# GpSimd's series on the sample states starts only when tile 1's additions of the identity are done

## The chip, the cores and the metric

The kernel runs on one core of a Trainium2 chip. The metric is the device time of one execution in microseconds (us), as a median of several. Beside it there is one profiled execution, of which the trace tells when each instruction ran on TensorE (PE), VectorE (DVE), ScalarE (ACT), GpSimd (POOL) and on the queue of SyncE (SP), which issues DMAs.

## What is computed

One step of a decoder layer for a prompt of 512 rows and 8 sample rows, all in float32: a combined projection, RWKV-7 time mixing on one half of the columns, sliding-window attention on the other, an output projection, cross-attention to a memory, and a mixture of 32 experts. The change concerns the time mixing. For the prompt it is a recurrence over 512 tokens; for the samples it is one step from a given state:

```python
def step(S, inp):
    r_t, w_t, k_t, v_t, a_t, b_t = inp
    sa = jnp.einsum('bhij,bhj->bhi', S, a_t)
    S = S * w_t[:, :, None, :] + sa[..., None] * b_t[:, :, None, :] + v_t[..., None] * k_t[:, :, None, :]
    return S, jnp.einsum('bhij,bhj->bhi', S, r_t)
```

## The kernel before

The program of each engine is written out by hand, and the engines meet at semaphores. SBUF is one tensor, `arena`, cut into regions; PSUM is eight banks, `bank`, that go round in an order fixed by `bank_plan()`: a product may be written into a bank only when the product eight places earlier has been copied or added away.

The prompt's recurrence is done in chunks of 64 tokens, two to a tile of 128 rows, so there are four tiles (0 to 3). For each tile a triangular system is solved by doubling. TensorE forms products called AB and N0; VectorE puts them into SBUF (L2286, L2292); step X0 adds the identity to the first factor, in one instruction for four heads (L2300) and in two for the other four (L2303), which raise the semaphore `state_ready` (`s_st`) by two for each tile. TensorE's level 1 waits for it (`s_st` at least 2t + 2), and levels 1 to 5 each multiply (XM) and have VectorE add the product (L2309, L2313). Between a tile's levels, steps of the tile before it are woven in, in the order of the table `RECUR_ORDER`: U (L2325 multiplies the state by its decay, L2331 adds), S (L2336 adds to the state), and rq, the rotation of the attention's queries (L2253 times the sines, from PSUM; L2254 the query times the cosines, both in SBUF; L2256 the sum of the two). For tile 1 VectorE's order from the additions on is X0, U, level 1, S, rq, level 2, U, rq, level 3, S, rq.

The samples' step runs on GpSimd, which is otherwise idle there. The 8 samples' states are a region SS of 128 partitions by 32 rows by 64 columns, worked on in eight parts of 128 by 256. GpSimd multiplies the states by a (L859) and by the decay (L861); VectorE sums the former (L2245, step `sample` 0, behind tile 0's level 3 in the table) and raises `sample_sums_ready` (`s_ssa`). Then follows the second part of the series, four times eight instructions: the sums times b (L864), added to the states (L867), v times k (L870), added to the states (L873). The eight last raise `s_ss`; SP waits for it to write the states out, and VectorE, at `sample` 1 in tile 2, to multiply them by r (L2248) and sum (L2249). The next step in GpSimd's program is the gathering of rows for the experts.

Between two of GpSimd's parts the waits on its own chain are of this form:

```python
pool.wait_ge(s_ssa, 1)
for p in parts:
    tt(Stmp[:, p, :], along(1), across(ssa, p), ALU.mult).then_inc(s_pch, 1)
for n, p in enumerate(parts):
    pool.wait_ge(s_pch, 9 + n)
    tt(SS[:, p, :], SS[:, p, :], Stmp[:, p, :], ALU.add).then_inc(s_pch, 1)
```

Much earlier, in the front stage, GpSimd scales the normed operand by eight instructions of 128 by 520 (L834), while VectorE scales a projected chunk (L2071) and prepares a few columns (L2093).

Of the kernel before, what the change touches and what calls it, by code (L numbers as in the profile page):

```python
# [224 lines left out]
def small_kernel(nc, A, O):  # L225
    plan = bank_plan()
    place = {key: n for n, (key, _) in enumerate(plan)}
    rank, count = {}, {"v": 0, "a": 0}
    for key, e in plan:
# [3 lines left out]
    with ExitStack() as ctx:  # L233
        def sem(name):
            return ctx.enter_context(nc.semaphore(name))
# [256 lines left out]
        s_st = sem("state_ready")  # L492
# [110 lines left out]
        for key, s, _, _ in loads:  # L603
            cnt[s] += 16
            slot_of[key], loaded_at[key] = s, cnt[s]
# [13 lines left out]
        def _(sp):  # L619
# [11 lines left out]
            for t in range(1, TILES):  # L631
                sp.dma_start(x[:, t, :], A["x_prompt"][0, t * P:(t + 1) * P, :]).then_inc(s_x[t], 16)
            sp.dma_start(x[0:NS, 4, :], A["x_sample"][:, 0, :]).then_inc(s_x[4], 16)
            _, s, src, k = loads[0]
            sp.dma_start(weights(("w_in", 3))[:, :, 0:2 * P], src[:, :, 0:2 * P]).then_inc(s_wfirst, 16)
            sp.dma_start(weights(("w_in", 3))[:, :, 2 * P:], src[:, :, 2 * P:]).then_inc(s_w[s], 16)
# [183 lines left out]
        def _(pool):  # L820
# [31 lines left out]
            def along(i):  # L852
                return sv[:, i, :].unsqueeze(1).to_broadcast([P, 4, HD])

            def across(a, p):
                return a[:, p].unsqueeze(2).to_broadcast([P, 4, HD])
# [3 lines left out]
            for p in parts:  # L860
                tt(SS[:, p, :], SS[:, p, :], along(3), ALU.mult).then_inc(s_pch, 1)  # L861
            pool.wait_ge(s_ssa, 1)
            for p in parts:
                tt(Stmp[:, p, :], along(1), across(ssa, p), ALU.mult).then_inc(s_pch, 1)  # L864
            for n, p in enumerate(parts):
# [1825 lines left out]
```

## Time and profile before

| what | value |
|---|---|
| median of 3 runs | 768.24 us (766.04 to 768.33) |
| the profiled execution: its own time | 767.87 us |
| its span, from the first to the last instruction | 766.0 us |
| mean granted TensorE clock | 0.92 of full |
| TensorE busy with matmuls | 664.7 us, 87% of the span |
| VectorE busy | 366.6 us, 48% |
| ScalarE busy | 222.1 us, 29% |
| GpSimd busy | 99.8 us, 13% |
| chain that ended last, by engine | PE 74%, DVE 17%, issue 3%, DMA 3%, ACT 2% |

Times in the trace count from the start of the span. A busy share is a mean over all stages; what an engine waits for is read in the stage itself. The chain that ended last is followed back from the end of the program, at each step to what released the instruction. An instruction that has started and cannot go on counts as busy, so a stall within an instruction shows as a long instruction and not as a gap.

### The profile page before, as it was taken

To read this page: it belongs to the slowest core of one execution; us is meant where nothing else is said; L and a number is where in the kernel's file an instruction comes from. 1 tells how busy PE (TensorE), PEld (TensorE's weight loads), DVE (VectorE), ACT (ScalarE), POOL (GpSimd) and SP (SyncE) were. 2 spreads that over 40 slices of the span, in tenths; PEclk is the share of its full clock that TensorE was granted. 3 is DMA by queue.
4 is the path that set the end of the run, shared out by engine and by line. 5 is a ranking of instruction groups with operands and counts; after the bars stand their busy time and mean duration, and the time that the engine had idled before them with its cause. 6 is when DMAs were issued, how large, how long until landed. Compare 5 with 4: busy or idle time off the path is not lost.

```text
span 766.0 us, 16438 instructions
## 1 busy us (share of the span) xinstructions
PE 664.7 (87%) x7094; PEld 496.2 (65%) x7094; DVE 366.6 (48%) x739; ACT 222.1 (29%) x568; POOL 99.8 (13%) x130
## 2 busy tenths in 40 slices
PE   7999999999975798977899999999983399999923
PEld 6864887888865686867755447765543277777711
DVE  3420129996148779765552231555535722222217
ACT  4250104241433142357322011433311012222214
POOL 0040000000289100000000000000000134343210
PEclk9999999999999699996799999999995599999976
DMA  8833322000220100033023802023669389999635
GB/s 279 327 111 110 111 93 72 1 1 0 64 68 3 58 5 4 3 65 146 28 110 68 328 0 110 28 83 110 220 270 398 128 308 410 408 406 402 256 125 230
DMA packets 43533, 113.91 MB, mean 149 GB/s; under 512 B 10203, under 2 KB 14741, under 8 KB 42156
## 3 DMA queue, kind: packets, MB, share of 16 engines
q1 hardware_dynamic: 38004, 102.18, 36.2%
q0 software_dynamic: 4864, 8.53, 3.1%
q10 hardware_dynamic: 592, 2.13, 0.7%
q8 instruction: 57, 0.93, 0.5%
q14 instruction: 16, 0.13, 0.1%
HBM read 105.88 MB, written 16.24 MB: 159 GB/s over the span
## 4 chain that ended last, share of the span: by engine, by line
PE 74%; DVE 17%; issue 3%; DMA 3%; ACT 2%; SPq 0%; POOL 0%; POOLq 0%; DVEq 0%
PE bank L929 53%; PE bank L1651 8%; PE bank L933 6%; PE bank L1665 4%; PE bank L1637 3%; DVE arena L2300 1%; DVE arena L2120 1%; PE bank L1659 1%; DMA arena<-pair_d 1%; DVE arena L2179 1%; DVE arena L2618 1%; DMA arena<-in_x_prompt 1%; DMA arena<-hn_d,arena 1%; DVE arena L2286 1%; DMA pair_d<-arena 1%
## 5 line engine op out<-in xcount | busy, mean ns | idle before, releaser
L929 PE MATMUL bank<-arena 64*64 64x64 f32 (+13 forms) x5294 | 493.4, 297 | 65.9 <-DMA arena<-pair_d 12.0
L929 PEld LDWEIGHTS bank<-arena 64*64 64x64 f32 (+6 forms) x5294 | 360.1, 159 | 190.1 <-issue 119.6
L1651 PEld LDWEIGHTS bank<-arena 128*64 128x64 f32 x1024 | 58.4, 138 | 19.7 <-issue 19.7
L933 PE MATMUL bank<-arena 128*128 128x128 f32 (+4 forms) x392 | 55.7, 294 | 12.9 <-DMA arena<-in_tables 4.5
L885 POOL DMA_INDIRECT arena<-hn_d,arena x16 | 16.7, 1044 | 376.0 <-DVE arena L2557 354.2
L933 PEld LDWEIGHTS bank<-arena 128*128 128x128 f32 (+4 forms) x392 | 48.6, 161 | 24.1 <-issue 6.6
L1651 PE MATMUL bank<-arena 128*64 128x128 f32 x1024 | 63.4, 276 | 0.0
L2578 DVE TENSOR_TENSOR arena<-bank,arena 128x512 f32<-128x512 f32 x32 | 22.1, 692 | 54.3 <-PE bank L1637 54.3
L1756 ACT COPY arena<-bank 128x260 f32<-128x260 f32 x40 | 14.8, 375 | 101.9 <-PE bank L929 101.9
L889 POOL DMA_INDIRECT pair_d<-arena x32 | 31.8, 993 | 60.2 <-ACT arena L1986 53.2
L1665 PE MATMUL bank<-arena 128*64 128x512 f32 x128 | 34.5, 618 | 0.9 <-ACT arena L1982 0.9
L2396 DVE TENSOR_TENSOR arena<-arena,bank 128x512 f32<-128x512 f32 x14 | 9.6, 688 | 48.1 <-PE bank L929 48.1
L1986 ACT COPY arena<-bank 128x512 f32<-128x512 f32 x32 | 18.7, 585 | 45.3 <-PE bank L1665 45.3
L1922 ACT ACTIVATE arena<-arena 128x1024 f32<-128x1024 f32 (+1 forms) x10 | 10.6, 1056 | 69.0 <-DVE arena L2396 50.5
L2076 DVE COPY arena<-arena 128x9 f32<-128x9 f32 x14 | 2.4, 171 | 58.2 <-ACT arena L1756 57.9
L1637 PE MATMUL bank<-arena 128*128 128x128 f32 x128 | 23.7, 312 | 7.4 <-DMA arena<-hn_d,arena 7.3
L2589 DVE TENSOR_TENSOR arena<-arena,bank 128x64 f32<-128x64 f32 x32 | 7.1, 221 | 40.4 <-ACT arena L1980 40.4
L842 POOL TENSOR_TENSOR arena<-arena 128x256 f32<-128x256 f32 x8 | 4.9, 618 | 152.5 <-PE bank L929 152.5
L1637 PEld LDWEIGHTS bank<-arena 128*128 128x128 f32 x128 | 17.4, 197 | 9.9 <-issue 7.5
L1865 ACT COPY arena<-bank 128x256 f32<-128x256 f32 x32 | 10.3, 375 | 36.9 <-PE bank L929 36.9
L1982 ACT COPY arena<-bank 128x64 f32<-128x64 f32 x32 | 6.8, 212 | 42.7 <-PE bank L1659 42.7
L1831 ACT ACTIVATE arena<-arena 128x256 f32<-128x256 f32 (+2 forms) x33 | 15.4, 469 | 7.3 <-DVE arena L2183 7.2
(260 smaller groups left out, 573.2 us busy)
## 6 DMA issues: line engine op xcount, KB each, us to landing
arena<-in_w_exp_gate SPq DMA_DIRECT2D x32, 512.0 KB, 11.1
arena<-in_w_exp_up SPq DMA_DIRECT2D x32, 512.0 KB, 12.6
arena<-in_w_exp_down SPq DMA_DIRECT2D x32, 512.0 KB, 13.4
arena<-in_w_in SPq DMA_DIRECT2D x4, 2048.0 KB, 8.7
arena<-in_x_prompt SPq DMA_DIRECT2D x8, 512.0 KB, 5.9
arena<-in_w_out SPq DMA_DIRECT2D x2, 2048.0 KB, 8.3
arena<-in_cache_mem_k SPq DMA_DIRECT2D x8, 512.0 KB, 8.2
arena<-in_cache_mem_v SPq DMA_DIRECT2D x8, 512.0 KB, 3.7
```

The costliest lines, as they stand in the source:

```text
L885: pool.indirect_dma_start(dst, None, hn_d, bass.IndirectOffsetOnAxis(rows.bitcast(U32), 0), bounds_check=NT - 1, oob_is_err=False).then_in ...
L889: pool.indirect_dma_start(half_rows, bass.IndirectOffsetOnAxis(rows.bitcast(U32), 0), src, None, bounds_check=2 * PAIRS_E - 1, oob_is_err= ...
L929: last[0] = pe.matmul(out, lhsT, rhs, start=start, stop=stop, skip_group_check=True)
L933: last[0] = pe.transpose(out, in_, ident[0:n, 0:n])
L1637: ins = pe.transpose(bX[(2 * p + i) % 3][:, k * P:(k + 1) * P], xk[:, 4 * i + k, :], ident)
L1651: ins = pe.matmul(o[BS * g:BS * g + BS, 0:2 * BS].rearrange("p (a f) -> p a f", a=2), rows[:, k, :], w[:, 0:2, lo:lo + BS], start=k == 0, ...
L1665: ins = pe.matmul(bY[b % 2][BS * n:BS * n + BS, :], actT, wdn[b % NW][:, n * 512:(n + 1) * 512], start=True, stop=True, skip_group_check=True)
L1756: return act.copy(dst, o[:, 0:HALF])
L1831: ins = act.activation(sm[:, h, 0:W], sm[:, h, 0:W], ACT.Exp, bias=stat[0:rows, 8 + h:9 + h], accum_out=stat[0:rows, 16 + h:17 + h])
L1922: link(act.activation(junk[0:R, :], x[0:R, t, :], ACT.Square, accum_out=ms))
L1986: act.copy(yb[b % NB3], bY[b % 2][:, :]).then_inc(s_ay, 1)
L2578: tt(xTe[p % 2][:, 4 * i:4 * i + 4, :], bX[n % 3][:, :].rearrange("p (k n) -> p k n", k=4), g, ALU.mult) \
```

## The change

GpSimd's program gets one more wait, on `state_ready` at 4, which is reached when both X0 additions of tile 1 (the second of the four tiles) are done:

```diff
             for p in parts:
                 tt(SS[:, p, :], SS[:, p, :], along(3), ALU.mult).then_inc(s_pch, 1)
             pool.wait_ge(s_ssa, 1)
+            pool.wait_ge(s_st, 4)
             for p in parts:
                 tt(Stmp[:, p, :], along(1), across(ssa, p), ALU.mult).then_inc(s_pch, 1)
```

The lines behind the new one rise by one. No engine's order changes. On GpSimd, in the series on the sample states, this stood before, with the semaphores waited for in brackets:

```order
L859 TENSOR_TENSOR arena<-arena 128x256 x7
L861 TENSOR_TENSOR arena<-arena 128x256 x8
L864 TENSOR_TENSOR arena<-arena 128x256 [waits sample_sums_ready]
L864 TENSOR_TENSOR arena<-arena 128x256 x7
L867 TENSOR_TENSOR arena<-arena 128x256 [waits pool_chain] x8
```

and this stands there now:

```order
L859 TENSOR_TENSOR arena<-arena 128x256 x7
L861 TENSOR_TENSOR arena<-arena 128x256 x8
L865 TENSOR_TENSOR arena<-arena 128x256 [waits state_ready,sample_sums_ready]
L865 TENSOR_TENSOR arena<-arena 128x256 x7
L868 TENSOR_TENSOR arena<-arena 128x256 [waits pool_chain] x8
```

Nothing moved; the first instruction of the second part has a second condition. On VectorE, from tile 1's additions (L2301 and L2304 in the new file) to the next addition of a level's product, the new program has:

```order
L2301 TENSOR_TENSOR arena<-arena 128x256 [waits emptied_by_vector,emptied_by_scalar]
L2304 TENSOR_TENSOR arena<-arena 64x256 x2
L2326 TENSOR_TENSOR arena<-arena 128x256 [waits state_ready]
L2332 TENSOR_TENSOR arena<-bank,arena 64x4x64 [waits psum_full,vector_chain]
L2332 TENSOR_TENSOR arena<-bank,arena 64x4x64 [waits psum_full]
L2310 TENSOR_TENSOR arena<-arena,bank 128x256 [waits psum_full]
L2314 TENSOR_TENSOR arena<-arena,bank 64x256 [waits psum_full]
L2314 TENSOR_TENSOR arena<-arena,bank 64x256
L2337 TENSOR_TENSOR arena<-arena,bank 128x256 [waits psum_full]
L2254 TENSOR_TENSOR arena<-bank,arena 128x260 [waits psum_full]
L2255 TENSOR_TENSOR arena<-arena 128x260
L2257 TENSOR_TENSOR arena<-arena 128x260 [waits emptied_by_vector,vector_chain]
```

It is the order of before with the line numbers one higher; `arena` is SBUF and `bank` PSUM.

## Rows read from the trace of the kernel before

**Rows 1.** Timeline of VectorE, 228 to 260 us: start, us taken, engine, line, operation.
```profile
228.93 2.29 DVE L2245 TENSOR_REDUCE arena<-arena 128x32 f32<-128x2048 f32 x1
...
232.33 0.41 DVE L2309 TENSOR_TENSOR arena<-arena,bank 128x256 f32<-128x256 f32 x1
...
240.53 11.21 DVE L2300 TENSOR_TENSOR arena<-arena 128x256 f32<-128x256 f32 x1 [0.20 <-ACT arena L1865]
251.77 0.85 DVE L2303 TENSOR_TENSOR arena<-arena 64x256 f32<-64x256 f32 x2
252.66 0.42 DVE L2325 TENSOR_TENSOR arena<-arena 128x256 f32<-128x256 f32 x1
...
253.86 0.42 DVE L2309 TENSOR_TENSOR arena<-arena,bank 128x256 f32<-128x256 f32 x1
...
257.49 0.42 DVE L2254 TENSOR_TENSOR arena<-arena 128x260 f32<-128x260 f32 x1
257.94 0.43 DVE L2256 TENSOR_TENSOR arena<-arena 128x260 f32<-128x260 f32 x1
259.99 0.42 DVE L2309 TENSOR_TENSOR arena<-arena,bank 128x256 f32<-128x256 f32 x1 [1.62 <-PE bank L929]
```

**Rows 2.** Timeline of VectorE, tile 2's additions and the steps behind them.
```profile
278.27 0.43 DVE L2300 TENSOR_TENSOR arena<-arena 128x256 f32<-128x256 f32 x1 [0.20 <-ACT arena L1865]
278.73 0.85 DVE L2303 TENSOR_TENSOR arena<-arena 64x256 f32<-64x256 f32 x2
...
281.80 0.42 DVE L2309 TENSOR_TENSOR arena<-arena,bank 128x256 f32<-128x256 f32 x1 [0.62 <-PE bank L929]
...
292.32 0.43 DVE L2253 TENSOR_TENSOR arena<-bank,arena 128x260 f32<-128x260 f32 x1 [0.34 <-PE bank L929]
```

**Rows 3.** Timeline of GpSimd, the second part of the series on the states.
```profile
231.29 4.63 POOL L864 TENSOR_TENSOR arena<-arena 128x256 f32<-128x256 f32 x8 [3.23 <-DVE arena L2245]
235.88 5.53 POOL L867 TENSOR_TENSOR arena<-arena 128x256 f32<-128x256 f32 x8
241.36 4.64 POOL L870 TENSOR_TENSOR arena<-arena 128x256 f32<-128x256 f32 x8
245.95 5.50 POOL L873 TENSOR_TENSOR arena<-arena 128x256 f32<-128x256 f32 x8
```

**Rows 4.** Timeline of TensorE's matmuls around the gap; in brackets idle time and releaser.
```profile
243.02 1.61 PE L929 MATMUL bank<-arena 64*64 64x64 f32 x80
252.68 1.13 PE L929 MATMUL bank<-arena 64*64 64x64 f32 x32 [8.05 <-DVE arena L2303]
```

**Rows 5.** Windows: stretch, its us, busy us of each engine, granted clock, DMA.
```profile
244.70:247.50 2.80, 0.00 (x0) 0.00 (x0) 2.80 (x1) 0.73 (x3) 2.80 (x6) 1.00 0.00 0
247.60:252.60 5.00, 0.00 (x0) 0.00 (x0) 4.96 (x3) 0.00 (x0) 3.85 (x6) 0.50 0.06 26
252.70:261.20 8.50, 8.35 (x179) 7.24 (x180) 5.17 (x13) 1.29 (x4) 0.00 (x0) 0.50 0.26 105
261.30:268.00 6.70, 6.48 (x283) 5.69 (x284) 5.27 (x14) 2.10 (x7) 0.00 (x0) 1.00 0.02 5
```

**Rows 6.** GpSimd's L834 (durations in ns), and VectorE's timeline beside it.
```profile
L834 POOL TENSOR_TENSOR arena<-arena x8: 1095/1098/1562, 44.8 to 52.7; 128x520 f32<-128x520 f32 x8
...
38.14 0.70 DVE L2071 TENSOR_TENSOR arena<-arena 128x520 f32<-128x520 f32 x1 [1.94 <-ACT arena L1756]
45.23 1.23 DVE L2071 TENSOR_TENSOR arena<-arena 128x520 f32<-128x520 f32 x1 [6.39 <-ACT arena L1756]
...
49.69 0.94 DVE L2093 TENSOR_SCALAR arena<-arena 128x4 f32<-128x4 f32 x1
```

**Rows 7.** Timelines of VectorE, at 266 us, and of TensorE, 262.5 to 265.95 us.
```profile
265.98 0.43 DVE L2253 TENSOR_TENSOR arena<-bank,arena 128x260 f32<-128x260 f32 x1 [0.37 <-PE bank L929]
...
262.29 3.87 PE L929 MATMUL bank<-arena 64*64 64x64 f32 x152
```

**Rows 8.** Timelines of SP's queue and of VectorE: who needs the finished states.
```profile
251.48 0.35 SPq L689 DMA_DIRECT2D out_sample_wkv<-arena  x1
298.22 0.33 SPq L692 DMA_DIRECT2D ys_d<-arena  x1
...
293.58 2.29 DVE L2248 TENSOR_TENSOR arena<-arena 128x2048 f32<-128x2048 f32 x1
```

## The prediction

> **What bounds the kernel now.** I read the chain that ended last first, because it says which engine to follow: in this stretch it alternates between TensorE and VectorE, and its longest single VectorE piece is one instruction, line L2300, the addition of the identity to tile 1's first factor. The timeline of VectorE then shows it: 11.21 us from 240.53 us [rows 1], where the same addition for tile 2 takes 0.43 us and the two half additions behind it (L2303) 0.85 us together [rows 2]. The timeline of GpSimd shows what lies beside it: the second part of its series on the sample states, four times eight instructions from 231.29 us to 245.95 + 5.50 = 251.45 us [rows 3]. L2300 ends 0.28 us after that, and then all goes at its usual pace. So L2300 was not waiting for data; it stood until GpSimd had no instruction left. What sets it apart is that both its inputs lie in SBUF. In the same series L2309, which has one input in PSUM, took its usual 0.41 us [rows 1]. TensorE pays: it is idle for 8.05 us until L2303 lets it go on [rows 4], and its granted clock falls to half (1.2 GHz) in that idle time and stays there for the first 8.5 us of work after it [rows 5].
>
> **The change, part by part.** It removes no work and adds one condition: GpSimd's L864 (L865 in the new file) also waits until tile 1's additions are done. (Lines here are those of before; below the new one they rise by one.)
>
> *What is removed.* GpSimd is ready at 231.29 us and now sits until the additions end. L2300 starts at 240.53 us as before, takes 0.43 us, and L2303 0.85 us behind it, with 0.03 us between: done at 241.84 us in place of 252.62, 10.78 us earlier. TensorE had finished its earlier work at 243.02 + 1.61 = 244.63 us, so its next product starts there and not at 252.68: 8.05 us gained at this place.
>
> *What is moved.* GpSimd's 32 instructions span 251.45 - 231.29 = 20.16 us. The same row gives the start after a release: the sum L2245 ended at 231.22 us and GpSimd began 0.07 us later. VectorE's own next instruction, L2325 (the state times its decay, both inputs in SBUF), begins 0.04 us after the additions [rows 1]. So VectorE should come first by 0.03 us, and GpSimd's first instruction stands beside a 0.42 us L2325. The price of that is in the other place where both meet: of the eight L834 on GpSimd one took 1.562 us against 1.098, that is 0.46 us more, beside a VectorE instruction of 0.70 us [rows 6]; scaled to 0.42 us I take 0.28. The series then ends at 241.84 + 0.07 + 0.28 + 20.16 = 262.35 us.
>
> *What is late next.* Queued on VectorE behind L2325 are L2331, L2309, L2313, L2336, L2253, all with an input in PSUM, which pass. Then comes L2254, the query times its cosines, again with both inputs in SBUF. It began at 257.49 us; moved by 8.05 it arrives at 249.44 at the latest, and sooner if TensorE's clock stays up, in any case more than 10 us ahead of the series' end. If it stands as L2300 did, it ends 0.28 us after the series, at 262.63 us, where it ended at 257.91 before: 4.72 us later. The cover has gone from one stalled instruction to another, and the series now starts 10.9 us later, so its end does too.
>
> *What of that reaches the end.* L2256 (0.43 us) follows, then L2309 at 263.13 us. It began at 259.99 before, after 1.62 us of waiting for TensorE [rows 1]; TensorE's product for it will lie ready, so the delay shrinks to 3.1 us. TensorE cannot run far ahead meanwhile: its eight banks go round, and the next product of level 3 needs the bank that L2309 empties. Up to that place its work took from 252.68 to about 262 us before, nearly all at half the clock, so some 5 us at the full one: begun at 244.63 it is done near 250, and TensorE is idle from there to 263.6 us, longer than before. I expect the clock to fall again. From L2309 on VectorE was busy without a break until 265.61 us, then waited 0.37 us for TensorE and took L2253 at 265.98 [rows 7]. Lower bound: VectorE sets the pace and TensorE keeps up, so the 0.37 us go too: +2.75 us. Upper bound: the 3.87 us of matmuls up to that place [rows 7], which ran at the full clock, take twice that from 263.6 us: L2253 at 271.3, or +5.3 us. The clock came back 8.5 us after TensorE resumed [rows 5], which would be 272.1 us here, so I take a value near the upper end, **+4.7 us**.
>
> *What costs nothing.* SP's write of the new sample states is issued at 251.48 us and will be at 262.4; its next wait behind it ends at 298.22 us, and VectorE's product with the finished states (L2248) starts at 293.58 us [rows 8], so 31 us cover it. GpSimd's own 10.6 us of waiting hold nothing else: the next thing in its program waits for the routing, far behind.
>
> The sum is 767.87 + 4.7 = 772.6 us. The profiled execution (span 766.0) lies 0.4 us under the median of 768.24, less than the spread of the runs.
>
> **The rivals.**
> *The port is given away between two instructions.* In the front stage L2071 arrived at 45.23 us, inside GpSimd's burst of eight L834, and took 1.23 us against 0.70: it waited 0.53 us, for the first of eight and no longer; L2093, inside a later one, took 0.94 us in all and was through before the burst ended [rows 6]. If L2254 and its like are treated so, the stall is gone: 8.05 us, and TensorE's half clock with it. How much that is shows in the time between the first L2309 after the additions and the L2253 named above: 265.98 - 253.86 = 12.12 us in tile 1, 292.32 - 281.80 = 10.52 in tile 2 at the full clock [rows 1, 2, 7], so 1.6 us more. Against it stand eight VectorE instructions with two SBUF inputs within the series (L2325 twice, L2254 and L2256 three times) at about 0.4 us of waiting each, 3.2 us: 767.87 - 8.05 - 1.6 + 3.2 = 761.4 us. For it speak two arrivals out of two in the L834 burst; against it, that L2300 arrived within the seventh L867, met seventeen ends of instructions of this very series, and was let in at none before the last. The L834 are longer (1.1 us against 0.6 to 0.7) and handle 520 columns, not 256; I hold that for the difference. The Trainium skill ("SBUF — State Buffer", Who interferes with whom) says that a VectorE instruction with two SBUF inputs contends with a GpSimd one that reads SBUF, and that whichever starts first has the shared port for that whole instruction, the other blocking until it finishes. As to which instructions contend, rows 1 agree; by the rule as to how long, this rival would be the outcome, and rows 1 speak against that with 11.21 us. I give it 18%.
>
> *GpSimd is first after all.* The 0.03 us by which L2325 leads are small. If GpSimd's first instruction has the port before it, L2325 stands for all of the series, 241.91 + 20.16 + 0.28 = 262.35 us, where it ended at 253.08: +9.3 us, and what follows repeats the course of before behind a long idle time: 777.1 us. The starts in rows 1 and 3 speak against it; 12%.
>
> That the wait does nothing can be excluded: GpSimd is there at 231.22 us and the additions are not done before 241.84.
>
> **How the numbers follow.** The forecast case has 70%: 770.6 to 773.2 us by its two bounds, 769.5 to 774.5 with the spread of the runs. The other slow case has 12%, the fast one 18%. The range leaves out the fast case and reaches to the second slow one: 769.5 to 778. A measurement of this kernel tells about 0.3%, 2.3 us. The forecast case stays under that only near its lower bound, some 6 in 100; so slower 0.76, the same 0.06, faster 0.18. The likeliest is 772.6 us.
>
> **What would show it.** Right: in the new profile the addition to tile 1's first factor takes 0.43 us, GpSimd's series runs from about 242 to 262 us, and L2254's first instance takes 10 us or more and ends 0.3 us behind GpSimd; TensorE has its long gap behind it, and the granted clock is halved there. Wrong: L2254 takes under 1.5 us (the port changes hands, first rival), or L2325 takes about 20 us (second). If L2254 is long and the time still falls, the later delay was absorbed behind a wait I have not seen; the place to look is the stretch from 266 to 300 us.

## The result and the profile after

The change makes the kernel faster: 758.57 us, the median of four runs (757.49 to 759.70), against 767.74 us (766.04 to 768.33) for the kernel before on the same chip. The ratio is 0.9884, with a 95% interval of 0.9858 to 0.991. (Every ratio here leaves out executions that took over 1.5% more than the fastest one of their kernel.) The forecast said slower, 772.6 us, so its sign was wrong. What came is the first rival, whose time had been worked out as 761.4 us. The profiled execution took 757.56 us, with a span of 755.7 us and a mean granted clock of 0.929.

The timeline of VectorE after, for the stretch of [rows 1] (start, us taken, engine, line, operation, in brackets the idle time ahead and its releaser):

```profile
241.75 0.43 DVE L2301 TENSOR_TENSOR arena<-arena 128x256 f32<-128x256 f32 x1 [0.20 <-DVE arena L2319]
242.20 0.85 DVE L2304 TENSOR_TENSOR arena<-arena 64x256 f32<-64x256 f32 x2
243.09 0.42 DVE L2326 TENSOR_TENSOR arena<-arena 128x256 f32<-128x256 f32 x1
...
246.11 0.42 DVE L2310 TENSOR_TENSOR arena<-arena,bank 128x256 f32<-128x256 f32 x1 [0.62 <-PE bank L930]
...
248.12 0.87 DVE L2255 TENSOR_TENSOR arena<-arena 128x260 f32<-128x260 f32 x1
249.02 0.84 DVE L2257 TENSOR_TENSOR arena<-arena 128x260 f32<-128x260 f32 x1
250.10 0.42 DVE L2310 TENSOR_TENSOR arena<-arena,bank 128x256 f32<-128x256 f32 x1 [0.24 <-PE bank L930]
...
251.44 0.66 DVE L2326 TENSOR_TENSOR arena<-arena 128x256 f32<-128x256 f32 x1
...
253.74 0.84 DVE L2257 TENSOR_TENSOR arena<-arena 128x260 f32<-128x260 f32 x1
...
256.60 0.43 DVE L2254 TENSOR_TENSOR arena<-bank,arena 128x260 f32<-128x260 f32 x1 [0.23 <-PE bank L930]
256.94 0.69 DVE L2255 TENSOR_TENSOR arena<-arena 128x260 f32<-128x260 f32 x1
257.67 0.73 DVE L2257 TENSOR_TENSOR arena<-arena 128x260 f32<-128x260 f32 x1
...
263.18 0.42 DVE L2254 TENSOR_TENSOR arena<-bank,arena 128x260 f32<-128x260 f32 x1
263.51 1.05 DVE L2255 TENSOR_TENSOR arena<-arena 128x260 f32<-128x260 f32 x1
264.59 0.84 DVE L2257 TENSOR_TENSOR arena<-arena 128x260 f32<-128x260 f32 x1
...
269.43 0.43 DVE L2301 TENSOR_TENSOR arena<-arena 128x256 f32<-128x256 f32 x1 [0.20 <-ACT arena L1866]
```

The addition L2301 takes 0.43 us. The first L2255, of which the forecast said that it would stand for over 10 us, takes 0.87 us, and no single VectorE instruction beside the series takes more than 1.05 us. The timeline of GpSimd after, answering to [rows 3], shows that the series does lie beside all of that:

```profile
243.20 4.81 POOL L865 TENSOR_TENSOR arena<-arena 128x256 f32<-128x256 f32 x8 [13.92 <-DVE arena L2304]
247.96 6.33 POOL L868 TENSOR_TENSOR arena<-arena 128x256 f32<-128x256 f32 x8
254.25 5.20 POOL L871 TENSOR_TENSOR arena<-arena 128x256 f32<-128x256 f32 x8
259.40 5.74 POOL L874 TENSOR_TENSOR arena<-arena 128x256 f32<-128x256 f32 x8
```

It runs from 243.20 to 259.40 + 5.74 = 265.14 us, 21.94 us in place of 20.16. VectorE's instructions with two SBUF inputs are let in between GpSimd's, and each side pays some tenths. The Trainium skill ("SBUF — State Buffer", Summary: rules for kernel authors) says that when a VectorE instruction has two SBUF inputs and the GpSimd one reads SBUF, the second to issue blocks until the first has finished; the 0.66 to 1.05 us here, 0.24 to 0.63 us of them waiting, agree with that, the 11.21 us of [rows 1] do not.

TensorE's matmuls after, answering to [rows 4], and windows of the two stretches behind the additions, answering to [rows 5] (stretch, its us, busy us of PE, PEld, DVE, ACT and POOL, granted clock, DMA):

```profile
242.45 1.58 PE L934 MATMUL bank<-arena 128*128 128x128 f32 x12
243.96 5.01 PE L930 MATMUL bank<-arena 64*64 64x64 f32 x220
249.43 2.76 PE L930 MATMUL bank<-arena 64*64 64x64 f32 x104 [0.46 <-issue]
252.71 4.24 PE L930 MATMUL bank<-arena 64*64 64x64 f32 x148 [0.52 <-DVE arena L2332]
...
266.87 2.56 PE L930 MATMUL bank<-arena 64*64 64x64 f32 x128 [0.96 <-DVE arena L2314]
```

```profile
241.70:254.40 12.70, 11.61 (x427) 10.13 (x421) 10.20 (x22) 6.43 (x19) 11.20 (x17) 0.96 0.02 5
254.40:262.90 8.50, 8.22 (x263) 6.76 (x261) 7.70 (x16) 2.39 (x6) 8.50 (x14) 1.00 0.03 6
```

The gap of 8.05 us is gone; the longest left up to tile 2's additions is 0.96 us, behind the two waits of VectorE at 263.51 and 264.59 us. The clock, which was 0.50 for 8.5 us, is at 0.96 to 1.00, the level of 2.4 GHz. The chain that ended last now follows TensorE for 77% of the span (74% before) and VectorE for 15% (17%):

```profile
PE 77%; DVE 15%; issue 3%; DMA 3%; ACT 2%; SPq 0%; POOLq 0%; DVEq 0%; ACTq 0%
```

**Where the time came from.** From the start of tile 1's first addition to its first addition of a level's product it took 253.86 - 240.53 = 13.33 us before [rows 1] and 246.11 - 241.75 = 4.36 us after: 8.97 us less. From there to the sines of level 3 (L2253, now L2254) it took 12.12 us before and 256.60 - 246.11 = 10.49 us after: 1.63 us less, which I put down to the half clock (tile 2 took 10.52 us for the same at the full one). Together 10.60 us. The execution after came to the additions 1.22 us later than the one before, so the place is 9.38 us earlier in the span; tile 2's additions are 278.27 - 269.43 = 8.84 us earlier [rows 2], and the end of the span 10.3 us (766.0 to 755.7). The 0.54 us lost between the place and tile 2 lie behind VectorE's last two waits. From the sines at 263.18 us to tile 2's addition it took 6.25 us after; the same stretch before began here:

```profile
272.77 0.42 DVE L2253 TENSOR_TENSOR arena<-bank,arena 128x260 f32<-128x260 f32 x1
```

and took 278.27 - 272.77 = 5.50 us [rows 2], 0.75 us less; between the sines of level 3 and these, 0.21 us were gained. Behind tile 2 another 1.5 us are gained, which I did not follow; the medians differ by 9.17 us.

### The profile page after: what moved, and what is told of

Read it like the earlier page. It is cut to its first block, busy times and chain, and to the rows that moved or that the text cites. A ratio compares the mean times of both kernels' runs of the same rounds, so it can differ in the third digit from the quotient of the medians.

```text
span 755.7 us, 16439 instructions
## 1 busy us (share of the span) xinstructions
PE 661.8 (88%) x7094; PEld 492.0 (65%) x7094; DVE 359.1 (48%) x739; ACT 222.8 (29%) x568; POOL 101.7 (13%) x130
## 4 chain that ended last, share of the span: by engine, by line
PE 77%; DVE 15%; issue 3%; DMA 3%; ACT 2%; SPq 0%; POOLq 0%; DVEq 0%; ACTq 0%
PE bank L930 55%; PE bank L1652 8%; PE bank L934 6%; PE bank L1666 4%; PE bank L1638 3%; DVE arena L2121 1%; PE bank L1660 1%; DVE arena L2180 1%; DMA arena<-in_x_prompt 1%; DMA arena<-pair_d 1%; DMA arena<-hn_d,arena 1%; DVE arena L2207 1%; DVE arena L2314 1%; DMA pair_d<-arena 1%; ACT arena L1852 1%
## 5 line engine op out<-in xcount | busy, mean ns | idle before, releaser
L934 PE MATMUL bank<-arena 128*128 128x128 f32 (+4 forms) x392 | 54.7, 291 | 13.8 <-DMA arena<-in_tables 4.6
L934 PEld LDWEIGHTS bank<-arena 128*128 128x128 f32 (+4 forms) x392 | 47.8, 160 | 24.7 <-issue 6.5
L1866 ACT COPY arena<-bank 128x256 f32<-128x256 f32 x32 | 10.3, 375 | 25.8 <-PE bank L930 25.8
```

What stands on the lines that cost most here:

```text
L934: last[0] = pe.transpose(out, in_, ident[0:n, 0:n])
```

## The experiments

The forecast failed because one thing had been read from one instance: an instruction with two SBUF inputs that arrives in the series stands until the series ends. So the question is what makes L2300 stand for 17 ends of GpSimd's instructions when others are let in at the next end, or at the one after where they arrive in the last 0.08 us of an instruction. The theories, by the letters that the expectations use: **A**, the form of the addition (the repeated identity); **B**, the moment within GpSimd's instruction at which it arrives; **C**, the state of the port, a series that began alone being uninterruptible; **D**, the copy on VectorE just ahead of it; **E**, its two waits; **F**, its place in the program; **G**, the closeness of GpSimd's instructions after a long run in which nobody else had the port. E and F were never tried singly; e18 and e16 below answer them, since they leave both alone.

**e1, e2: the addition's inputs.** e1 reads an identity written out for four heads in place of the repeated one; e2 swaps the two inputs. Both against the kernel before.

```diff
-tt(Xi[:, 0:4, :], ABs[t % 2][:, 0:4, 1, :], idb, ALU.add).then_inc(s_st, 1)
+tt(Xi[:, 0:4, :], ABs[t % 2][:, 0:4, 1, :], wide_ident, ALU.add).then_inc(s_st, 1)
```

> The kernel before, without the added wait; only tile 1's (and every tile's) first addition takes its identity from a written-out copy of 128 by 256 in place of one block of 64 columns read four times. Theory A (that instruction's own form, a second input read with a repeat, is what keeps it out while GpSimd runs back to back): the addition takes under 1.5 us in place of 11.2, and the time falls to 757 to 761 us. Theory B (the moment of its arrival within a GpSimd instruction decides, not its form): the addition still takes 10 to 12 us and the time stays within 766 to 770 us.

```diff
-tt(Xi[:, 0:4, :], ABs[t % 2][:, 0:4, 1, :], idb, ALU.add).then_inc(s_st, 1)
+tt(Xi[:, 0:4, :], idb, ABs[t % 2][:, 0:4, 1, :], ALU.add).then_inc(s_st, 1)
```

> The kernel before with the two inputs of the first addition exchanged, so that the repeated identity is the first input and the strided factor the second. Theory A with the repeat in the second input as the cause: under 1.5 us, 757 to 761 us. Theory A with any repeat as the cause, or theory B: 10 to 12 us and 766 to 770 us.

Measured: the addition took 10.95 us in e1 and 10.94 us in e2 (769.48 and 769.16 us in all, the kernel before 766.98 beside them). Neither the repeated input nor its side is what keeps it out.

**e3, e4: the moment of arrival.** A small memset ahead of GpSimd's second part shifts the whole series against VectorE.

```diff
 pool.wait_ge(s_ssa, 1)
+pool.memset(arena[:, 52000:52064], 0.0)
```

> The kernel before with one GpSimd memset of 128 by 64 unused words ahead of the second part of its series, so that all 32 instructions run some 0.1 to 0.3 us later against VectorE's addition. Theory A: the addition still takes 10.9 to 11.6 us, ends 0.28 us behind the series, 766 to 770 us. Theory B: it is let in at the next instruction's end, under 1.5 us, and the time is 757 to 761 us.

```diff
 pool.wait_ge(s_ssa, 1)
+pool.memset(arena[:, 52000:52256], 0.0)
```

> As the run before, with a memset of 128 by 256, so a shift of some 0.3 to 0.6 us, about half to one whole GpSimd instruction. Theory A: still 11 us and more for the addition, 766 to 770 us. Theory B: under 1.5 us here, or in the run with the smaller shift, or in both, and 757 to 761 us there.

The timelines of e4, of GpSimd and of VectorE:

```profile
232.56 0.31 POOL L863 MEMSET arena<- 128x256 f32 x1 [2.55 <-DVE arena L2246]
...
247.51 5.49 POOL L874 TENSOR_TENSOR arena<-arena 128x256 f32<-128x256 f32 x8
```

```profile
241.81 11.47 DVE L2301 TENSOR_TENSOR arena<-arena 128x256 f32<-128x256 f32 x1 [0.20 <-ACT arena L1866]
```

The addition stood 11.47 us in e4, again to 0.28 us behind the series' end, and 10.22 us in e3 (769.82 and 768.71 us). Over the kernels so far it had arrived 0.11, 0.12, 0.16, 0.27 and 0.53 us into an instruction of GpSimd and stood each time. B falls.

**e5, e6: a plain instruction early in the series before, and the addition's form in the series after.** e5 gives VectorE one more sum of two SBUF tables, behind L2292, in the tenth of GpSimd's 32 instructions. e6, against the changed kernel, puts a copy of the addition into the series, where L2255 is let in.

```diff
+if t == 1:
+    tt(arena[:, 52000:52256], cosT[:, 0:256], sinT[:, 0:256], ALU.add)
```

> The kernel before with one more VectorE instruction, which writes words that nobody reads: the sum of two contiguous blocks of 128 by 256 in SBUF, at tile 1's N0, where VectorE waits anyway and GpSimd is in the middle of its second part. Theory A (the form of tile 1's addition keeps it out; now its factor, read in rows of 64 with a step of 256 words): this plain probe takes under 1.5 us, and the addition behind it still 10 to 12 us; 766 to 770 us. Theory C (the state of the port: a series that GpSimd has begun with nobody else at the port is not interrupted, whoever asks): the probe itself stands until the series ends, some 14 us, the addition behind it takes 0.43 us, and the time is 767 to 773 us.

```diff
+if t == 0 and n == 0:
+    tt(arena[:, 52000:52256].rearrange("p (h t) -> p h t", h=4), ABs[1][:, 0:4, 1, :],
+       chunk_ident.unsqueeze(1).to_broadcast([P, 4, CH]), ALU.add)
```

> The changed kernel with one more VectorE instruction of just the form of the addition (the same factor in rows of 64, the same repeated identity, written where nobody reads), ahead of the first product of the query with its cosines, so in the middle of GpSimd's series. Theory A: it stands until the series ends, 12 to 16 us, and the time rises to 767 to 773 us. Theory C: it is let in at the end of a GpSimd instruction, under 1.5 us, and the time stays at 757 to 761 us.

The timeline of VectorE in e5, the probe and the addition:

```profile
235.57 0.69 DVE L2295 TENSOR_TENSOR arena<-arena 128x256 f32<-128x256 f32 x1
...
239.48 0.42 DVE L2302 TENSOR_TENSOR arena<-arena 128x256 f32<-128x256 f32 x1 [0.20 <-ACT arena L1865]
```

This neither A nor C had expected: the probe was let in and took 0.69 us, though the series had begun alone, and so was everything behind it. The addition itself hit a free moment (0.42 us). One instruction that the program has no need of brought 759.69 us, beside 769.02 for the kernel before. In e6 the copied addition took 1.03 us, within what others there take (762.21 us in all). A falls, and C as it was put.

**e7, e8: an early probe, and the addition in four.** e7 gives VectorE a small instruction that is all but through when GpSimd begins; e8 splits the addition by heads.

```diff
 dve.tensor_reduce(ssa, Stmp, X, ALU.add).then_inc(s_ssa, 1)
+tt(arena[:, 52000:52064], cosT[:, 0:64], sinT[:, 0:64], ALU.add)
```

> The kernel before with one small VectorE sum of two SBUF blocks of 128 by 64, written where nobody reads, right behind the sum that releases GpSimd's second part, so that VectorE is at the port when that part begins. Theory A: tile 1's addition takes 10 to 12 us as before, 766 to 770 us. Theory C: with VectorE served once at the start, the addition is let in later, under 1.5 us, and the time is 757 to 761 us.

```diff
+for h in range(4):
+    ins = tt(Xi[:, h, :], ABs[t % 2][:, h, 1, :], chunk_ident, ALU.add)
+ins.then_inc(s_st, 1)
```

> The kernel before with the first addition as four instructions of 128 by 64, one for each head, with neither a step nor a repeat in any operand. Theory A: each is let in within 1.2 us, the four take 2 to 4 us in all in tile 1, and the time is 759 to 763 us. Theory C: the first stands for about 11 us, and the time is 767 to 771 us.

The addition took 11.37 us in e7 (768.9 us). In e8 the four quarters stand in one row of VectorE's timeline:

```profile
241.00 11.69 DVE L2301 TENSOR_TENSOR arena<-arena 128x64 f32<-128x64 f32 x4 [0.20 <-ACT arena L1865]
```

The first of them took 11.29 us and the others 0.21 us each (770.2 us): whatever comes first stands, however small. An instruction that is served as the series begins doesn't help.

**e9 to e13 and e15: the copy ahead (D).** Behind the failures of A to C I suspected L2318, the copy out of PSUM that VectorE runs just ahead of the addition. e9 makes it an addition of zeros; e10 puts a short sum, with one input in PSUM, between copy and addition; e13 makes it a product with 1. e11 and e12 put a copy ahead of the product with the cosines in the changed kernel, of 256 columns and of 64. e15 is e9 once more.

```diff
-dve.tensor_copy(Gt, o[:, :]).then_inc(evac["v"], 1)
+tt(Gt, o[:, :], zero_word.to_broadcast([P, 512]), ALU.add).then_inc(evac["v"], 1)
```

> The kernel before, without the added wait; the VectorE copy out of PSUM that stands right ahead of the addition is written as a sum with a word of zero that is read for every column, so no copy instruction stands there and the values are the same. Theory D (a copy as VectorE's last instruction before it leaves an instruction with two SBUF inputs standing until GpSimd pauses; behind any other it is let in at the next instruction's end): tile 1's addition takes under 1.5 us, 757 to 760 us. Theory E (it is the two waits, for ScalarE's and VectorE's own semaphores, right ahead of it): 10 to 12 us and 766 to 770 us.

```diff
-dve.tensor_copy(Gt, o[:, :]).then_inc(evac["v"], 1)
+dve.tensor_copy(Gt, o[:, :])
+tt(arena[:, 52000:52064], o[:, 0:64], cosT[:, 0:64], ALU.add).then_inc(evac["v"], 1)
```

> The kernel before with the copy kept and one small VectorE sum of 128 by 64 (one input in PSUM, written where nobody reads) between it and the addition. Theory D: the addition takes under 1.5 us, 757 to 761 us. Theory E: 10 to 12 us, 766 to 770 us. If a copy's effect outlasts an instruction that does not use the shared port, 10 to 12 us as well: then the run with the copy in the other place decides.

```diff
-tt(ropeT, o[:, 0:HALF], sinT[:, hs], ALU.mult).then_inc(evac["v"], 1)
+ins = tt(ropeT, o[:, 0:HALF], sinT[:, hs], ALU.mult)
+if t == 0 and n == 0:
+    ins = dve.tensor_copy(arena[:, 52000:52256], o[:, 0:256])
+ins.then_inc(evac["v"], 1)
```

> The changed kernel with a VectorE copy of 128 by 256 out of PSUM, written where nobody reads, right ahead of the first product of the query with its cosines, which is in the middle of GpSimd's series. Theory D: that product, 0.87 us in the changed kernel, now stands until the series ends, 10 to 15 us, and the time rises to 768 to 774 us, about what was predicted for the change. Theory E: it takes under 1.5 us and the time stays at 757 to 761 us.

In e12 the copy's line is `dve.tensor_copy(arena[:, 52000:52064], o[:, 0:64])`, so that the product arrives within an instruction of GpSimd and not at its end.

> The changed kernel with a copy of 128 by 64 out of PSUM right ahead of the first product of the query with its cosines. In the run with a copy of 128 by 256 that product began 0.59 us into a GpSimd instruction, in the short time in which none holds the port, and passed; with the shorter copy it begins about 0.2 us sooner, in the middle of an instruction. Theory D (behind a copy, an instruction with two SBUF inputs that finds the port taken stands until GpSimd pauses): 10 to 15 us for the product, 768 to 774 us. Theory F (the stall in the kernel before belongs to that place and not to the copy): under 1.5 us, 757 to 763 us.

```diff
-dve.tensor_copy(Gt, o[:, :]).then_inc(evac["v"], 1)
+ts(Gt, o[:, :], 1.0, None, ALU.mult).then_inc(evac["v"], 1)
```

> The kernel before with the copy ahead of the addition written as a product with the constant 1.0, an instruction with one input and a scalar. If the copy instruction alone leaves the addition standing: under 1.5 us for tile 1's addition, 757 to 763 us. If any instruction with a single input does so, and only a sum of two inputs does not: 10 to 12 us, 766 to 770 us.

> The kernel of the run without the copy once more, because its times lay apart, 757 to 768 us. Theory D: tile 1's addition under 1.5 us in the profiled execution again, times around 757 to 761 us. If the addition is let in by luck alone, some executions stand as before: then a profiled execution of 765 us or more shows the addition at over 10 us.

The addition in VectorE's timeline, first in e9 and then in e15, which is the same program:

```profile
241.54 0.77 DVE L2302 TENSOR_TENSOR arena<-arena 128x256 f32<-128x256 f32 x1 [0.20 <-ACT arena L1865]
```

```profile
240.48 10.51 DVE L2302 TENSOR_TENSOR arena<-arena 128x256 f32<-128x256 f32 x1 [0.20 <-DVE arena L2320]
```

e9 misled me. Its profiled execution let the addition in, and I took that for D; but of its four times (759.67, 765.04, 768.33, 756.95 us) only two were short, and e15 stood: 767.27 us, the median of ten, the shortest 764.64, ratio 0.9992 (0.9955 to 1.0029). The addition stood in e10 (11.38 us; 766.07 in all) and e13 (11.49 us; 769.28) too. e11 told nothing (the product arrived at an end, 0.43 us; 761.86). e12 did, by the copy and the product behind it:

```profile
248.94 0.21 DVE L2256 COPY arena<-bank 128x64 f32<-128x64 f32 x1
249.07 0.76 DVE L2258 TENSOR_TENSOR arena<-arena 128x260 f32<-128x260 f32 x1
```

The product came behind a copy, in the middle of an instruction of GpSimd, and was let in; it took 0.76 us (762.9 us in all). D falls: behind a copy an instruction can be let in (e12), and without the copy the addition can stand (e15). What e9 and e15 show beside that: one and the same program can go either way.

**e14: both.** The changed kernel with e9's edit.

> The changed kernel with the copy written as a sum as well. Theory D: both remedies aim at the same stall, so together they give no more than one: 756 to 761 us, additions of 0.43 us, no VectorE instruction over 1.5 us beside the series. If the wait gives something of its own (less contention at the additions), up to 2 us below the run without copy on the same chip.

758.32 us, ratio 0.9891 (0.984 to 0.9943): what the change alone gives.

**e16, e17, e18: closeness (G).** What stood and what was let in could now be sorted. In all executions that stood, VectorE's first instruction at the port came in the 15th, 16th or 17th of the part's instructions on end. Where at most nine of GpSimd's instructions had gone by since a pause of GpSimd, or since a VectorE instruction had been let in, it did not stand. e16 keeps the kernel before and makes each GpSimd instruction of the part wait for the one ahead; e17 gives VectorE a sum of 520 columns at the start, so that GpSimd's first instruction has to share; e18 adds one pause only, ahead of the ninth instruction: the first L867 waits for all eight L864 and not for the first.

```diff
-for p in parts:
+for n, p in enumerate(parts):
+    pool.wait_ge(s_pch, 8 + n)
     tt(Stmp[:, p, :], along(1), across(ssa, p), ALU.mult).then_inc(s_pch, 1)
...
-    pool.wait_ge(s_pch, 9 + n)
+    pool.wait_ge(s_pch, 16 + n)
```

> The kernel before, without the added wait; each GpSimd instruction of the second part waits until the one ahead of it is complete, so that they no longer run into each other (in the traces the next one starts 0.04 to 0.06 us before the end of the one ahead). Theory G (GpSimd's instructions follow so closely that after a long undisturbed run no moment is left in which the port is free, and an instruction that comes then stands until the series pauses): tile 1's addition takes under 1.5 us in every execution, the time is 756 to 761 us and no longer falls into two groups; the series is 2 to 5 us longer. If closeness has nothing to do with it: the addition 10 to 13 us, 766 to 772 us.

```diff
 dve.tensor_reduce(ssa, Stmp, X, ALU.add).then_inc(s_ssa, 1)
+tt(arena[:, 52000:52520], cosT, sinT, ALU.add)
```

> The kernel before with one VectorE sum of two SBUF blocks of 128 by 520, written where nobody reads, right behind the sum that releases GpSimd's second part: it holds the port as that part begins, as the decay product does in the changed kernel, and GpSimd's first instruction has to wait 0.2 to 0.6 us. Tile 1's addition then arrives fourteen instructions later, where in the changed kernel the longest time without VectorE at the port was eight. If what counts is that the series began behind VectorE: under 1.5 us, 757 to 761 us. Theory G, in which it is the length of the undisturbed run: 10 to 12 us in most executions, 766 to 770 us.

```diff
 for n, p in enumerate(parts):
-    pool.wait_ge(s_pch, 9 + n)
+    pool.wait_ge(s_pch, 16 if n == 0 else 9 + n)
```

> The kernel before with one pause in GpSimd's second part: the first of the additions behind the eight products waits for all eight. Tile 1's addition then arrives six or seven instructions after a pause. Theory G with the undisturbed run as the cause: under 1.5 us in most executions, 757 to 762 us. If a pause does not help but only being served does: 10 to 12 us, 766 to 770 us.

e17, the probe at the start and the addition:

```profile
232.22 0.69 DVE L2246 TENSOR_TENSOR arena<-arena 128x520 f32<-128x520 f32 x1
...
242.91 10.32 DVE L2301 TENSOR_TENSOR arena<-arena 128x256 f32<-128x256 f32 x1 [0.20 <-DVE arena L2319]
```

e18, GpSimd and VectorE:

```profile
230.48 4.64 POOL L864 TENSOR_TENSOR arena<-arena 128x256 f32<-128x256 f32 x8 [3.10 <-DVE arena L2245]
235.20 5.71 POOL L867 TENSOR_TENSOR arena<-arena 128x256 f32<-128x256 f32 x8
```

```profile
239.71 0.61 DVE L2300 TENSOR_TENSOR arena<-arena 128x256 f32<-128x256 f32 x1 [0.20 <-ACT arena L1865]
240.36 1.59 DVE L2303 TENSOR_TENSOR arena<-arena 64x256 f32<-64x256 f32 x2
241.99 0.72 DVE L2325 TENSOR_TENSOR arena<-arena 128x256 f32<-128x256 f32 x1
```

In e18 the eight L864 end at 230.48 + 4.64 = 235.12 us and L867 begins at 235.20, a pause of 0.08 us. In the kernel before they overlap by 0.04 us (231.29 + 4.63 = 235.92, next at 235.88) [rows 3]. The rest is alike: in both the addition arrives 9.31 us after the sum's end, in the 15th instruction of the part. Before, it stood 11.21 us; with the pause seven instructions earlier it took 0.61. The time is 758.5 us, ratio 0.9882 (0.9852 to 0.9913). e16 gives the same, 758.3 us, ratio 0.9893 (0.9857 to 0.9928). Its addition took 0.58 us, and the pauses lengthen GpSimd's part to 25.0 us at no cost that shows (VectorE, then GpSimd):

```profile
241.03 0.58 DVE L2303 TENSOR_TENSOR arena<-arena 128x256 f32<-128x256 f32 x1 [0.20 <-ACT arena L1868]
```

```profile
231.80 5.49 POOL L865 TENSOR_TENSOR arena<-arena 128x256 f32<-128x256 f32 x8 [1.60 <-DVE arena L2248]
...
249.94 6.88 POOL L876 TENSOR_TENSOR arena<-arena 128x256 f32<-128x256 f32 x8
```

e17 stays at 767.25 us, ratio 0.999 (0.9936 to 1.0044): having been served sixteen instructions earlier is not enough.

**What is shown and what stays open.** Shown: VectorE's wait at the port depends on how long GpSimd has run without a break. With a pause the ten executions of e16 and e18 took 754.5 to 761.7 us, where 16 of 17 of the kernel before on that chip took 764.2 or more. Eleven profiled executions met it after 14 or more instructions on end and stood for the rest of the series (before, e1 to e4, e7, e8, e10, e13, e15, e17); one was let in (e9); after nine or fewer none stood. One pause is enough, with nothing else changed (e18). Open: the number between 9 and 14; why e9 was let in, and with it three single executions whose times were as short and which have no trace, so that it is not shown that their additions were let in (756.95 in e9, 756.7 in e17, 756.18 among the runs of the kernel before); and why it is so. That GpSimd's instructions begin before the one ahead has ended fits: the Trainium skill ("GPSIMD Engine Reference", Instruction dispatch) says that each of its cores goes on to the next instruction when its own share is done. That the cores drift apart over a long run until some core always holds the port is only argued; no run shows the cores singly.

None of the kernels beats the change by what can be measured: the change, e14, e16 and e18 lie between 758.3 and 758.6 us, with intervals that overlap. e18 has the same gain with the series at its old time, by one changed number.

## Why the prediction was wrong

**What bounds the kernel: right.** L2300's 11.21 us at the port, with TensorE's gap and its half clock behind it, were the cost; taking them away is the whole gain.

**What is removed: right, and a little small.** L2301 takes 0.43 us, the additions are done 1.30 us after they began, and TensorE no longer waits for them. 8.05 us were foreseen and 8.97 came. Of the 0.92 us more I take about 0.6 to be the half clock right behind the gap, where TensorE's first product took from 252.68 us to L2309 at 253.86 us before [rows 1, 4]; the sum had no term for that piece. The other 0.3 us are no gain of the change: TensorE's products ahead lay nearer to the additions in the execution after (L934 began 242.45 - 241.75 = 0.70 us behind L2301) than in the one before (241.56 - 240.53 = 1.03 us):

```profile
241.56 1.53 PE L933 MATMUL bank<-arena 128*128 128x128 f32 x12
```

**What is moved: right but for tenths.** L2326 led GpSimd by 243.20 - 243.09 = 0.11 us (0.03 foreseen), which excludes the second rival. GpSimd's series took 21.94 us, not 20.44: its instructions now also wait for VectorE's, 1.8 us in all over 20.16.

**What is late next: this step failed.** "If it stands as L2300 did, it ends 0.28 us after the series", and 4.72 us later than before. The first L2255 arrived at 248.12 us, 17 us ahead of the series' end (over 10 were foreseen), and took 0.87. The condition was the mistake. I had two kinds of evidence, L2300 in this series and L2071 and L2093 in the front stage [rows 6], and set the second aside because those GpSimd instructions handle 520 columns and not 256. The runs show that size was not the reason: instructions of 256 columns let VectorE in everywhere in the series after, in e5, e16 and e18 (a run of more than eight with 520 columns was not tried). The difference was the place in the run. The front-stage arrivals met a burst of eight. L2300 met the 15th instruction on end, and the first L2255 came eight instructions after L2326. In the changed kernel VectorE comes to the port every few instructions, with eight at most between, so GpSimd never runs alone for long. By that account the added wait helps twice: the additions meet an idle GpSimd, and the series lies where VectorE keeps breaking it up.

**What of that reaches the end:** the 4.7 us and the fall of the clock fall with that step; the clock stayed at 0.96 to 1.00.

**What costs nothing: right.** SP issues the write of the states at 265.17 us in the profile after, with its next one at 288.74, and VectorE needs the states at 284.09:

```profile
265.17 0.35 SPq L689 DMA_DIRECT2D out_sample_wkv<-arena  x1
288.74 0.33 SPq L692 DMA_DIRECT2D ys_d<-arena  x1
```

```profile
284.09 2.29 DVE L2249 TENSOR_TENSOR arena<-arena 128x2048 f32<-128x2048 f32 x1
```

**The first rival: right in kind, one term too large.** It gave back 3.2 us for eight waits of 0.4. Eight instructions did wait, and the excess over their usual 0.42 or 0.43 us, by the rows of VectorE above, is 0.45 + 0.41 + 0.24 + 0.41 + 0.27 + 0.30 + 0.63 + 0.41 = 3.12 us. But only a part of it lay on the path. Where VectorE still waited for TensorE behind them (0.24 us ahead of L2310 at 250.10, 0.23 ahead of L2254 at 256.60), TensorE was the later one. Where TensorE stood for VectorE they counted. One such place is the 0.24 us of L2326 at 251.44 us, through which the chain that ended last runs to TensorE's gap of 0.52 us:

```profile
251.44 0.67 DVE arena L2326
252.11 0.02 issue
252.13 0.44 DVE arena L2332
```

The other is the last two, which made the stretch to tile 2's addition 0.75 us longer. That is about 1.0 us, an estimate from these rows. With it in place of 3.2 the rival gives 767.87 - 8.05 - 1.6 + 1.0 = 759.2 us; 758.57 came. That it comes so near is in part luck: the place gained 10.60 us where the sum has 8.05 + 1.6 = 9.65, and the 1.22 us ahead of it and the 1.5 behind tile 2 are in no term. I should have asked of this term, as of the others, which engine is late there. The rival got no more than 18% because of L2300's one stall and of the size argument, which set the L834 aside.

## What to carry to other kernels

A stall seen once in a long series tells what can happen there and not what every arrival meets; before it is moved on to the next instruction in a sum, look for arrivals of the same kind elsewhere in the trace, and ask what was different in time (how long the other engine had run) before asking what was different in size. Where GpSimd runs a long series back to back beside VectorE instructions with two SBUF inputs, break the series with a wait on its own semaphore: 0.08 us of pause took away a stall of 11 us here, and even pauses at every instruction, 4.9 us of GpSimd's time, cost nothing that could be measured. And an experiment whose outcome can go either way needs several executions before it speaks for a theory: e9 looked like an answer and was luck.

## What was not expected of the hardware

The port between VectorE and GpSimd is not fair. In eleven of twelve traces an instruction that met GpSimd after 14 or more instructions on end stood through the rest of the series, 10.2 to 11.5 us, and small ones stood as long as large ones (128x64 in e8, 11.29 us). A pause of 0.08 us, up to seven instructions earlier, takes that to 0.61 us. The outcome is not fixed by the program: e9 and e15 are the same, with 0.77 us and 10.51 us for the same addition. It fits that whole executions of one program differ by about 10 us now and then (756.18 us once among the runs of the kernel before, where the others of that set took 764.18 to 769.59).
